# Sample tile after the prompt tiles, its state steps between feed-forward units, with the first group's projections ordered by the arrival of w_in

**Profile.** The page is one execution under the profiler, slowest core; times in us unless marked ns, Lnnn a source line. Parts: engine busy times, 40 slices in busy tenths (PEclk is TensorE's granted clock), DMA queues, the critical chain, the costliest instruction groups (busy, mean ns, idle before and its releaser), DMA issues.

```text
span 1156.0 us, 15774 instructions; the slowest of 8 cores (1142.2 to 1156.0 us)
## 1 busy us (share of the span) xinstructions
PE 890.2 (77%) x5088; PEld 450.3 (39%) x5088; DVE 377.8 (33%) x596; ACT 314.0 (27%) x645; POOL 421.7 (36%) x481
## 2 busy tenths in 40 slices
PE   1226565597786887587588779999976899999996
PEld 0212233333443433244344335555533444444442
DVE  0114555435555655645332211131101112121111
ACT  3011312234344545143442211311213111111011
POOL 3222322325665566456343233431322222220233
PEclk9976778787898999798798979999997999999998
DMA  9999588700231123114726489997242388883132
GB/s 191 172 199 162 118 161 150 183 3 35 90 110 40 37 71 112 37 37 127 93 53 85 56 180 141 139 119 70 76 138 79 109 73 74 77 78 29 56 109 91
DMA packets 147904, 114.40 MB, mean 99 GB/s; under 512 B 94433, under 2 KB 130401, under 8 KB 147826
## 3 DMA queue, kind: packets, MB, share of 16 engines
q0 software_dynamic: 114448, 49.82, 38.2%
q1 hardware_dynamic: 33378, 63.58, 17.7%
HBM read 140.38 MB, written 22.81 MB: 141 GB/s over the span
## 4 chain that ended last, share of the span: by engine, by line
PE 59%; issue 12%; DMA 10%; DVE 9%; POOL 6%; ACT 3%; POOLq 0%; DVEq 0%; ACTq 0%; SPq 0%
PE pp L427 41%; PE pp L583 13%; DMA o_ss<-mt 4%; DMA hT<-w_ada 4%; DVE mt L1118 2%; DVE xa L958 1%; PE pp L553 1%; POOL ro L1280 1%; ACT junk L672 1%; DVE oab L1073 1%; PE pp L603 1%; DMA xa<-x1d 1%; POOL xr L1389 1%; DMA qk<-w_gate 1%; POOL kx L1351 1%
## 5 line engine op out<-in xcount | busy, mean ns | idle before, releaser
L427 PE MATMUL pp<-hT,qk 128*128 128x512 bf16 x880 | 199.9, 384 | 13.1 <-DVE wI L1143 3.7
L427 PEld LDWEIGHTS pp<-hT,qk 128*128 128x128 bf16 x880 | 85.8, 99 | 116.1 <-issue 19.0
L427 PE MATMUL pp<-wI,hT 128*128 128x512 bf16 x512 | 127.3, 403 | 1.7 <-ACT hT L707 1.7
L1389 POOL TENSOR_TENSOR xr<-mt,xr 128x1024 f32<-128x1024 f32 x34 | 79.7, 2345 | 91.8 <-DVE mt L1118 91.8
L672 ACT ACTIVATE junk<-pp 128x128 bf16<-128x128 f32 (+1 forms) x102 | 53.7, 526 | 198.8 <-PE pp L583 134.8
L1118 DVE SCALAR_TENSOR_TENSOR mt<-pp,rm,Gbc 128x1024 f32<-128x1024 f32 x34 | 42.4, 1247 | 153.5 <-POOL rm L1280 153.5
L427 PE MATMUL pp<-hT,wI 128*128 128x512 bf16 x256 | 74.7, 444 | 9.0 <-DVE xS L979 9.0
L1413 POOL DMA_DIRECT2D qk<-w_gate x33 | 30.1, 912 | 136.6 <-PE pp L427 136.6
L427 PEld LDWEIGHTS pp<-wI,hT 128*128 128x128 bf16 x512 | 50.8, 102 | 65.2 <-issue 17.7
L1143 DVE TENSOR_TENSOR wI<-Pb,pp 128x512 bf16<-128x512 f32 x45 | 30.9, 687 | 133.8 <-ACT Pb L827 133.8
L1278 POOL TENSOR_SCALAR rm<-ssm 128x1 f32<-128x1 f32 x34 | 7.7, 225 | 177.1 <-ACT junk L672 177.0
(11 more groups left out here) (212 smaller groups left out, 1340.6 us busy)
## 6 DMA issues: line engine op xcount, KB each, us to landing
x1d<-xr SPq DMA_DIRECT2D x17, 512.0 KB, 2.8
xr<-x1d SPq DMA_DIRECT2D x17, 512.0 KB, 3.9
qk<-w_gate POOLq DMA_DIRECT2D x33, 256.0 KB, 5.8
xa<-xp SPq DMA_DIRECT2D x16, 512.0 KB, 9.4
xr<-xp SPq DMA_DIRECT2D x16, 512.0 KB, 4.5
xa<-x1d SPq DMA_DIRECT2D x16, 512.0 KB, 8.8
yp<-xr SPq DMA_DIRECT2D x16, 512.0 KB, 2.7
wI<-w_in POOLq DMA_DIRECT2D x6, 1024.0 KB, 55.3
```

What stands on the lines that cost most here:

```text
L427: i_ = e.matmul(out, lhsT=lhs(kc), rhs=rhs(kc), start=(kc == 0), stop=(kc == 7))
L1389: e.tensor_tensor(out=xr[:, i % 2, :], in0=mt[:], in1=xr[:, i % 2, :], op=ALU.add).then_inc(*(e_x1 if kind == "m" else e_y).at(i))
```

**Timings so far.**

- time, median of 3 runs (range): 1154.39 us (1153.88 to 1154.56)
- profiled execution: its own time, its span: 1157.78 us, 1156.0 us
- spans of the eight cores: 1142.2 to 1156.0 us
- PE / DVE / ACT / POOL busy: 77% / 33% / 27% / 36% of the span
- PE busy, 0 to 240 us: 109.7 us
- PE busy, 720 to 800 us (FFN, first super-group): 80.0 us
- DMA, 720 to 800 us: 1.09 of the 16 engines' time

**Computes.**

```python
def decoder_layer(x, c, s0, ...):
    mod = (silu(c) @ w_ada + b_ada)[:, None, :]
    sh1, sc1, g1, sh2, sc2, g2 = split(mod, 6)
    h = rmsnorm(x, norm_pre_mix) * (1 + sc1) + sh1
    zq, zf, zi, zg, zu, zv = split(h @ w_in)              # 1024 -> 6 x 512
    oa, s_new = hgrn2_mixer(zq, zf, zi, zg, lb, gnorm_w, s0)   # gated recurrence, 4 heads, state 128 x 128
    ob, v_rows = chunk_mlp_mixer(zu, zv, ln_g, ln_b, w_s, b_s) # gelu, layernorm, spatial mix of 128 tokens
    x = x + g1 * rmsnorm(concat(oa, ob) @ w_out, norm_post_mix)
    h2 = rmsnorm(x, norm_pre_ffn) * (1 + sc2) + sh2
    f = (silu(h2 @ w_gate) * (h2 @ w_up)) @ w_down        # 1024 -> 2816 -> 1024
    return x + g2 * rmsnorm(f, norm_post_ffn), s_new, v_rows
```

**Patch.** The sample tile becomes the last of the mixer's 17 tiles. Its projections stand in rounds 18 and 19, its 16 state steps behind the first 16 FFN units that follow the rounds (`REST`), one each, and its FFN units and its down projection in the second super-group. Rounds 4 to 7 are gone: the first group's projections are worked block by block in the order in which w_in is loaded, the blocks of F and Q in slices of one head. The state steps update in place in four buffers, which are the two of `xr`. The sections of w_ada from the third on come in quarters of 256 columns, through smaller buffers. GpSimd adds the residual of a tile at the end of its round, no longer before `value_rstd` and `output_rstd`. The transposes of group D stand behind the 6th, 7th and 8th down projection of the first super-group, and the load of that group ahead of the wait for the fifth tile's output.

```diff
-TI = list(range(17))
-PT = TI[1:]
-FG = [(0, 0)] + [(g, h) for g in range(1, 5) for h in range(4)]
-ROUNDS = range(4, 25)
+PT = list(range(1, 17))
+TO = PT + [0]
+FG = [(g, h) for g in range(1, 5) for h in range(4)][:15] + [(0, 0), (4, 3)]
+ROUNDS = range(8, 25)
 F_, Q_, I_, V_, G_, U_ = 0, 1, 2, 3, 4, 5
 WCOL = [512, 0, 1024, 2560, 1536, 2048]
-SECS = [1, 0, 2, 4, 3, 5]
 GOF = {1: 0, 0: 1, 4: 2, 3: 3, 2: 4, 5: 5}
+QUARTERS = [(sec, k) for sec in (2, 4, 3, 5) for k in range(4)]
...
-UNITS = [(0, 0, 0), (0, 0, 2), (0, 1, 0), (0, 1, 2), (0, 0, 1), (0, 1, 1)]
-UNITS += [(0, j, p) for j in range(2, NJ) for p in range(3)] + [(1, j, p) for j in range(NJ) for p in range(2)]
+UNITS = [(0, j, 0) for j in range(3)] + [(0, j, 1) for j in range(3)] + [(0, j, p) for j in range(3, NJ) for p in range(2)]
+UNITS += [(1, j, p) for j in range(NJ) for p in range(3)]
...
-DOWN = [list(range(9)), list(range(9, 17))]
-SEQ_AT = {4: range(0, 5), 5: range(5, 10), 6: range(10, 15), 7: range(15, 16)}
-UNITS_AT = {20: UNITS[0:4], 21: UNITS[4:8], 22: UNITS[8:12], 23: UNITS[12:16], 24: UNITS[16:20]}
+DOWN = [list(range(1, 9)), list(range(9, 17)) + [0]]
+YO = DOWN[0] + DOWN[1]
+UNITS_AT = {20: UNITS[0:3], 21: UNITS[3:7], 22: UNITS[7:11], 23: UNITS[11:15], 24: UNITS[15:19]}
+REST = [u for u in UNITS[19:] if u[0] == 0]
+AFTER_UNIT = {n: [("seq", n)] for n in range(NSAMP)}
+AFTER_UNIT.update({17: [("o", 0)], 18: [("tr", 0)], 20: [("wo", 0)], 24: [("tS", "S2", 0), ("tS", "S2", 1)]})
+D_AT = {5: (0, 1), 6: (2, 3, 4), 7: (5, 6, 7)}
...
-    out = [("ada", 1), ("ada", 0), ("tS", "S1", 0), ("tS", "S1", 1)]
-    out += [("trc", "0", c) for c in range(4)] + [("f", 0, 0)] + [("trc", "0", c) for c in range(4, 8)] + [("q", 0, 0)]
-    out += [("wsT",), ("rws",), ("rep",), ("zi", 0), ("zv", 0), ("zg", 0), ("zu", 0), ("biasS",)]
+    out = [("trc", "0", c) for c in range(4)] + [("ada", 1), ("ada", 0)] + [("trc", "0", c) for c in range(4, 8)]
+    for h in range(4):
+        out += [("f", 1, h), ("q", 1, h)]
+    out += [("zv", i) for i in (1, 2, 3, 4)] + [("trc", "1", 0), ("trc", "1", 1)]
+    out += [("zi", i) for i in (1, 2, 3, 4)] + [("trc", "1", c) for c in (2, 3, 4)]
+    out += [("wsT",), ("rws",), ("rep",)]
+    out += [("zu", i) for i in (1, 2, 3, 4)] + [("trc", "1", c) for c in (5, 6, 7)]
+    out += [("zg", i) for i in (1, 2, 3, 4)] + [("adq", 2, k) for k in range(4)] + [("gr", 0), ("gb", 0)]
...
+            out += [("q", s, r)] + quarters[0:1]
+            if R == 18:
+                out.append(("f", 0, 0))
+            out += [("zi", v), ("zu", v)] + quarters[1:2] + [("zg", v)]
+        if R == 18:
+            out.append(("q", 0, 0))
+        if R == 19:
+            out += [("zv", 0), ("zi", 0), ("zu", 0), ("zg", 0)]
         if m is not None:
             out.append(("tr", m))
-    out += [("wo", 16), ("gr", 1), ("gb", 1, 0), ("gb", 1, 1)]
-    done = sum(len(u) for u in UNITS_AT.values())
-    out += [("gu", u) for u in UNITS[done:] if u[0] == 0]
+    out += [("wo", 16), ("biasS",), ("sc", 0), ("kt", 0), ("spt", 0), ("gr", 1), ("gb", 1), ("gr", 2), ("gb", 2)]
+    for n, u in enumerate(REST):
+        out += [("gu", u)] + AFTER_UNIT.get(n, [])
     for n, i in enumerate(DOWN[0]):
         out.append(("dn", i))
         if n < 4:
             out += [("trc", "C", 2 * n), ("trc", "C", 2 * n + 1)]
-        elif n >= 5:
-            out += [("trc", "D", 2 * n - 10), ("trc", "D", 2 * n - 9)]
+        if n == 3:
+            out += [("gr", 3), ("gb", 3)]
+        out += [("trc", "D", c) for c in D_AT.get(n, ())]
...
+            sequence(0)
+            for n, u in enumerate(REST):
+                silu(u)
+                if n + 1 < NSAMP:
+                    sequence(n + 1)
+                if n == 16:
+                    oi_copy()
+                if n == 17:
+                    output_squares(0)
+                if n == 18:
+                    mixed_out(0)
+                if n == 20:
+                    out_square("m", 0)
...
+                slot = s0slot[j % 4]
                 e.wait_ge(*l_s0[j % 4].by(j // 4))
-                e.tensor_tensor(out=snew[k].rearrange("p (h v) -> p h v", h=4), in0=s0slot[j % 4].rearrange("p (h v) -> p h v", h=4),
+                e.wait_ge(*e_s0b.by(j))
+                e.tensor_tensor(out=slot.rearrange("p (h v) -> p h v", h=4), in0=slot.rearrange("p (h v) -> p h v", h=4),
                                 in1=bc(PLS[:, j:j + 1], [[16, 4], [0, 128]]), op=ALU.mult).then_inc(*e_sn1.at(j))
                 e.wait_ge(*e_sn1.by(j))
                 e.wait_ge(*e_sds.by(j))
-                e.tensor_tensor(out=snew[k], in0=snew[k], in1=bank(4), op=ALU.add).then_inc(*e_sn2.at(j))
+                e.tensor_tensor(out=slot, in0=slot, in1=bank(4), op=ALU.add).then_inc(*e_sn2.at(j))
...
+            for n, u in enumerate(REST):
+                product(u)
+                if n < NSAMP:
+                    sequence(n)
+                if n == 18:
+                    gated_outputs(0)
+                if n == 20:
+                    post_norm("m", 0)
...
+            for ch in (2, 3, 0, 1):
                 load_ada(ch)
-            for k in range(6):
-                e.dma_start(out=wI[:, k], in_=win_v[:, :, WCOL[k]:WCOL[k] + 512]).then_inc(*l_win[k].at(k))
+            for h in range(4):
+                e.dma_start(out=wI[:, F_, :, h * 128:(h + 1) * 128], in_=win_v[:, :, WCOL[F_] + h * 128:WCOL[F_] + (h + 1) * 128]).then_inc(*l_win["f", h].at(0))
+                e.dma_start(out=wI[:, Q_, :, h * 128:(h + 1) * 128], in_=win_v[:, :, WCOL[Q_] + h * 128:WCOL[Q_] + (h + 1) * 128]).then_inc(*l_win["f", h].at(1))
+            for k in (V_, I_, U_, G_):
+                e.dma_start(out=wI[:, k], in_=win_v[:, :, WCOL[k]:WCOL[k] + 512]).then_inc(*l_win[k].at(0))
...
                     out_rstd("m", x)
-                    residual("m", x)
                 if v is not None:
                     value_rstd(v)
...
+                if x is not None:
+                    residual("m", x)
...
+            for j in range(5):
+                e.dma_start(out=wd_at[j], in_=w_down[j * 128:(j + 1) * 128, :]).then_inc(*l_wd[j // 2].at(j))
+            wd_next = 5
+            for n, u in enumerate(REST):
+                if u[2] == 1:
                     blocks_upto(2 * u[1] + NRING)
+                if n == 16:
+                    gated_mix(0)
+                if n == 18:
+                    output_rstd(0)
+                if n == 20:
+                    out_rstd("m", 0)
+                    residual("m", 0)
+                if n == 21:
+                    e.wait_ge(*e_wo.by(0))
+                if n < 9 or 21 <= n < 25:
+                    for j in range(wd_next, min(wd_next + (1 if n < 9 else 2), NJ)):
+                        e.dma_start(out=wd_at[j], in_=w_down[j * 128:(j + 1) * 128, :]).then_inc(*l_wd[j // 2].at(j))
+                    wd_next += 1 if n < 9 else 2
...
             for j in range(4):
                 load_s0(j)
+            load_group("C")
             for j in range(NSAMP):
-                if j + 4 < NSAMP:
-                    e.wait_ge(*e_sn1.by(j))
-                    e.wait_ge(*e_s0b.by(j))
-                    load_s0(j + 4)
                 e.wait_ge(*e_sn2.by(j))
-                e.dma_start(out=o_ss[j].rearrange("h k v -> k h v"), in_=snew[j % 2].rearrange("p (h v) -> p h v", h=4)).then_inc(*s_ss[j % 2].at(j // 2))
+                e.dma_start(out=o_ss[j].rearrange("h k v -> k h v"), in_=s0slot[j % 4].rearrange("p (h v) -> p h v", h=4)).then_inc(*s_ss[j % 4].at(j // 4))
+                if j >= 1 and j + 3 < NSAMP:
+                    e.wait_ge(*s_ss[(j - 1) % 4].by((j - 1) // 4))
+                    load_s0(j + 3)
+            for k in range(4):
+                e.wait_ge(*s_ss[k].all())
+            load_x("x", 0)
+            load_x("y", YO[0])
+            store_x1(0)
+            for n, i in enumerate(YO):
+                if n == 0:
+                    e.wait_ge(*x1_stored(0))
+                    e.wait_ge(*e_xs.by(("S2", 0)))
+                if n == 4:
                     e.wait_ge(*e_trc.by(("C", 7)))
                     load_group("D")
+                if n > 0:
+                    e.wait_ge(*s_y[xbuf["y", YO[n - 1]]].by(YO[n - 1]))
+                if n + 1 < len(YO):
+                    load_x("y", YO[n + 1])
                 e.wait_ge(*e_y.by(i))
```

More of the change, by code:

```diff
@@ L92, in pe_order @@
         units = [("gu", u) for u in UNITS_AT.get(R, [])]
-        steps = [("seq", j) for j in SEQ_AT.get(R, [])]
+        quarters = [("adq",) + q for q in QUARTERS[4 + 2 * (R - 9):6 + 2 * (R - 9)]] if 9 <= R <= 14 else []
         if v is not None:
             out.append(("f", s, r))
-        if R == 4:
-            out += [("sc", 0), ("kt", 0), ("spt", 0)]
-        out += steps[0:1]
         if m is not None:
@@ L109, in pe_order @@
         if R == 20:
-            out += units[0:2]
+            out += units[0:1]
         if v is not None:
             out.append(("zv", v))
-        out += steps[1:2]
```

(217 more changed lines are left out.)

572 lines of the change are left out of this document (278 added, 294 removed).

**Predicted.** Where the change acts, TensorE was taken not to be the limit, mostly waiting for 16 sample steps chained through the state's stores. Gains and added costs summed to -57, so 1097 us; predicted 1095 us, between 1055 and 1135 us.

**Outcome.** Run time went up by 2.3%.

The changed kernel takes 1181.74 us (median of 4 runs) against 1154.47 us before in the same comparison: ratio 1.0232, 95% interval 1.0212 to 1.0252, so 2.3% slower. One of the four runs (1266 us) fell in a slower state that kernels on all eight cores show in some executions; the ratios compare fast runs with fast runs. The prediction was 1095 us and faster. The profiled execution has a span of 1180.0 us on its slowest core.

A forecast was written before the change was run, and what follows sets the result against it.

The forecast's parts named there:

- 55 us for the steps: Sample steps among the feed-forward units: +43 us together, +7 for mixing and output projection, +5 for states meeting weights on DMA.
- Start, -95 us: Before the first mixing: the 16 sample steps leave the stretch where TensorE mostly waits; round 8 starts near 150 us.
- the 50 us behind the heads: Start, after four heads: four tiles through one gelu buffer, last blocks of w_in and gate rows, some 50 us.
- GpSimd's residual out of the chain, -24 us: 16 rounds: GpSimd's residual, 2.35 us, leaves the chain; about 1.5 us each comes back, -24.
- the sample's projections +12: Rounds 18 and 19: the sample tile's projections and recurrence inputs add 12 us.
- the quarters' 8: Quarters and a second pair of gate rows together add 8 us.
- Steps between the units, +43 us: Between full units: sixteen steps at 0.7 us each plus a hand-over of about 2 us, together +43.
- +7 for the sample's outputs: The sample tile's mixing and output projection add 7 us.
- +5 for DMA: Where the states' 8 MB meet the weights, on DMA engines already full there: +5 us.
- Second pair of gate rows, +4 of the 8: A second pair of gate rows, forecast in one term with the quarters: +8 us for both.
- Group D, -13 us: Group D's transposes, with a 16.1 us idle before: its load goes out a tile earlier, -13 us.
- The other side: DMA: sliced w_in holds the start until about 190 us, units stall another 60; ends near 1195 us; slower 0.08.

**Why the prediction was wrong.**

The main cause first. The change takes the 16 state steps of the sample tile, which had run while TensorE waited for loads anyway, and puts them between feed-forward units that had kept TensorE busy without a gap at a granted clock of 0.98. It wins 66.8 us at the start and pays 65.6 us there. Of these, 29.9 us are one wait repeated 16 times, 1.87 us each: the step's masked keys stand on VectorE behind the product of the unit just finished. Some 19 us are products at the lower clock (154.7 us of the stretch less 86.4 us for its 25 units, 33.0 us of waits and some 16 us of the sample tile's own products), where the kernel before had lost some 3 in this way. With nothing altered but the keys put ahead of the product, the kernel took 0.998 of the time before and not 1.023. The rest of the change costs another 25 us in the spans: 6.6 in the rounds, 8.4 in the gate rows behind them and 10.0 at the down projections. These make it slower rather than even.

That is where the time went. Against the forecast, which had charged 55 us for the steps, the largest misses are the start (28 us) and the down projections (23 us).

Point by point, each term as it was forecast:

- **Start, -95 us; measured -66.8.** The forecast was four heads in series at 9 us, 36 us, and then 50 us more, with the first mixing near 150 us; this leaves 64 us for the first product, which came at 75.8 us. The first failed step, 12 us, is that it took GpSimd's arithmetic to be ready when the data are. GpSimd also issues the weight loads, and its issues stand still while earlier loads are outstanding (the four sections of w_ada issued at 3.3 to 6.2 us landed 21 to 36 us later). The slices of one head make eight issues of two for F and Q; the last issue of w_in went out at 56.0 us (44.0 before), and the norm behind it at 58.3 us (47.3 before). GpSimd's timeline, changed kernel:

```profile
8.76 0.94 POOL L1333 DMA_DIRECT2D wI<-w_in  x1
28.34 0.89 POOL L1334 DMA_DIRECT2D wI<-w_in  x1 [18.64 <-issue]
29.21 0.89 POOL L1333 DMA_DIRECT2D wI<-w_in  x1
42.17 0.88 POOL L1334 DMA_DIRECT2D wI<-w_in  x1 [12.07 <-issue]
...
58.32 0.23 POOL L1345 TENSOR_SCALAR rp<-ssp 128x4 f32<-128x4 f32 x1 [0.24 <-POOL vst L1341]
```

  With the norm alone moved ahead, the first product came at 50.2 us but the next wait, for the first head on GpSimd, was 23.2 us, the first mixing came 2.8 us earlier, and the kernel took 0.8% less. The kernel with the three repairs (keys ahead of the product, two units in round 20, early norm) has it at 178.6 us; with the late loads moved behind the heads as well, the first mixing came at 157.9 us and the time fell by another 1.4%. Whether whole blocks of F and Q instead of slices would have done the same was not tried. The four heads were sized right: 8.4 to 10.2 us from one to the next by GpSimd's gates, 39 us from the first product to the last scaled q.

  The second failed step is the size of the 50 us behind the heads: from the last scaled q (114.8 us) to the first mixing passed 64 us, 10.1 of them one wait of TensorE for the normalised input of the next group, for which ScalarE starts the squares at 120.0 us and GpSimd the norm at 125.0 us. With the late loads moved this part was no shorter, 67 us from 90.7 us on, with 14.2 us in that wait. So those 157.9 us are near the forecast only because errors cancel: the first product, at 47.8 us, came 16 us earlier than assumed, the heads took 43 us and this part 17 us more than its 50. No run tried to shorten it.

  The Trainium skill, on the page DMA: Bandwidth & Descriptors, section SWDGE vs HWDGE vs iDMA, says that for a DMA issued from GpSimd it is GpSimd that computes the descriptors and appends them to rings. The trace agrees as far as that the issues sit on GpSimd at 0.9 us each; that it stands still for 12 and 19 us between them is shown by the rows above, not by the page.

- **GpSimd's residual out of the chain, -24 us; measured nothing.** The mechanism is in the traces: from the end of VectorE's gain to the end of the head norm 3.6 us in a round looked at, where it was 5.3 us. The failed step is that a shorter chain inside each of 16 rounds would shorten the whole by as much. With the residual put back the kernel took 1.0235 of the time before, against 1.0232, the same, and the rounds were 5 us longer in its trace, not 24. The new place has a small price too: in round 20 it stands, with 2.3 us, ahead of the issue of a ring buffer's load, at 512.1 us, for which TensorE waited 17.1 us. Most of that wait is not the residual's: the new order of units asks for a fifth and sixth ring buffer in that round, which the forecast left out, and with the residual put back the waits for these blocks still were 15.3 us. With the third unit moved out of the round the kernel took 1.5% less. The sample tile's projections bring a wait of their own: in the round ahead of them TensorE stands 12.4 us for VectorE's gain of the sample tile's input. The kernel before has one such wait of 9.0 us in its rounds, and no run altered either. Together, the rounds were forecast at -8 us (residual -24, the sample's projections +12, some 4 of the quarters' 8) and gave +6.6.

- **Steps between the units, +43 us, with +7 for the sample's outputs and +5 for DMA; measured +65.6.** The mechanism was right, and so was the hand-over: 2 us forecast, 1.87 us measured. The steps' own products were near it (0.7 us a step forecast, 0.6 measured). What was missing is the clock: in a stretch with such gaps TensorE was granted 0.85, not 0.98, some 19 us. Half of that, some 10 us, is shown to hang on the hand-over, since it went with it when the keys were put ahead; the rest stayed. The DMA term is hidden by the hand-over: once that was gone, 18.4 us of waits for the states' transfers appeared.

  The Trainium skill, on the page TensorE: Matmul & The Clock Gate, section Part 1: The HAM clock gate, says that "the default state is throttled, and activity releases the throttle". The trace agrees: busy without a gap the stretch had a granted clock of 0.98, and with 1.87 us idle in each step about every second unit starts at the lower level.

- **Second pair of gate rows, +4 of the 8; measured +8.4.** The stretch between w_out of tile 16 and the next unit holds two transposes and two spreads, each waiting for a copy of the one before, and 6.3 us for GpSimd's keys of the sample tile, which stand behind the arithmetic of tile 16; the forecast had nothing for that wait.

- **Group D, -13 us; measured -15.7 in that wait, but +10.0 in its stretch.** The wait fell from 16.1 to 0.4 us, as forecast. What the forecast left out: the last eight blocks of w_down (128 rows each) now go into the buffer of w_out, which the sample tile uses until 780 us, and GpSimd issues them from 786.5 us on, behind the sample tile's residual; TensorE waits 14.0 us for them. A further pair of gate rows holds it for another 10.5 us in the middle of the down projections. Neither was tried alone, so that these two make up the loss is read from the trace and not shown by a run.

- **The other side.** The forecast's strongest way to slower was the DMA, at 1195 us. The measured 1182 us lie near it, but the way there was another: in the changed kernel the waits for landed data are 17.1 and 14.0 us, both for loads that were issued late, and w_in, which was to hold the start, ends no wait of TensorE there.

The misses are +28 at the start, +15 in the rounds, +4 and +11 around the steps, +23 at the down projections: 81 us, from 57 us faster to 24 us slower in the spans.

**What to carry to other kernels.**

Work moved out of a stretch where the main engine idles into one where it is full has to bring its inputs with it: place every operand of the moved step on its engine ahead of whatever waits for the unit just finished, or the whole latency of that chain is paid at each step, and TensorE's clock on top. An engine that both issues loads and computes is not free while it issues; count the issues that stand ahead of its first arithmetic, and cutting a load into slices adds to them. Before a term for a shortened chain goes into a sum, look for what ends the stretch otherwise; undoing one edit in a timed run settles it. And when a forecast step comes out right, look at its parts: here the start of the repaired kernel was near the forecast only because errors cancelled.

**What the runs showed of the hardware.**

- With gaps of 1.87 us, one in every 5.9 to 7.6 us, the granted clock of TensorE was 0.85 over 111 us, where it had been 0.98 without gaps; with eight gaps of 0.6 to 11.9 us in place of these sixteen (18.4 us in all) it was 0.88 over 91 us. The same 16 matmuls of 128 x 512 take 3.45 us from start to end of the unit in some steps and about 5.1 us in others, at equal gaps before them.
- A load issued from GpSimd costs it 0.9 us. Of the first loads, the first seven went out one behind the other in both kernels, sliced or not; ahead of later ones GpSimd stood still, for 18.6 and 12.1 us in the changed kernel, 15.6 and 10.6 us before. With F and Q in slices the last load of w_in was issued 12 us later (56.0 us, not 44.0), of which six more issues account for some 5; over the first 60 us the DMA engines moved 155 GB/s, where it had been 181.
- Taking a wait away laid bare the next one each time: 29.9 us for keys became 18.4 us for states, a norm 11 us late became a wait of 23.2 us for the first head, and that one 18.5 us for w_in.
